# Four passages of a two-block kernel: GpSimd in VectorE's place for the sum of squares of the new residual

### Which function is being tuned?

```python
def rms_norm(x, gain):
    xf = x.astype(jnp.float32)
    y = xf * lax.rsqrt(jnp.mean(jnp.square(xf), -1, keepdims=True) + EPS)
    return (y * gain.astype(jnp.float32)).astype(x.dtype)

def first_block(x, ...):
    for layer in range(DEPTH):                      # DEPTH = 2
        u = rms_norm(x, norm_gains[layer, 0])
        mix = ab_mixer(u, ...) if layer % 2 == 0 else hgrn2_mixer(u, ...)
        x = x + rms_norm(mix, norm_gains[layer, 1])
        u = rms_norm(x, norm_gains[layer, 2])
        ff = conv_ffn(u, ffn_w_up[layer], ...)
        x = x + rms_norm(ff, norm_gains[layer, 3])
    return x
# reference(...) = second_block(first_block(x, ...), ...); the second block begins with an rms norm of x
```

### Which lines change?

In the four passages `gather` is given to GpSimd. `half_out` gets a GpSimd program of its own that holds nothing else; in `ffn` it follows the work that GpSimd has there already (the products of the two conv halves, and the low parts of two weight tiles). On VectorE the low parts of the two weight tiles then follow the low part of the last slab directly. Semaphores, their values, the order of the sum and the place where TensorE waits are the same. `load_inputs` still gathers on VectorE.

```diff
--- before.py
+++ after.py
@@ -254,13 +254,13 @@
         k = self.k
         k.nc.scalar.activation(out, k.x[:, m, :], ACT.Square).then_inc(self.squared, 1)
 
-    def gather(self, dve, square):
+    def gather(self, eng, tt, square):
         k = self.k
         for m in range(1, KD):
-            dve.wait_ge(self.squared, m + 1)
+            eng.wait_ge(self.squared, m + 1)
             if m > 1:
-                dve.wait_ge(self.gathered, m - 1)
-            k.nc.vector.tensor_tensor(k.rn[:, :], square(0) if m == 1 else k.rn[:, :], square(m), ALU.add).then_inc(self.gathered, 1)
+                eng.wait_ge(self.gathered, m - 1)
+            tt(k.rn[:, :], square(0) if m == 1 else k.rn[:, :], square(m), ALU.add).then_inc(self.gathered, 1)
 
     def root(self, act):
         k = self.k
@@ -394,7 +394,7 @@
                 if m == 3:
                     k.split_low(dve, 1, 2)
                     k.split_low(dve, 2, 3)
-            op.gather(dve, lambda m: k.y[:, m, :])
+            op.gather(dve, nc.vector.tensor_tensor, lambda m: k.y[:, m, :])
             dve.wait_ge(loaded, 16)
             ch = Chain(dve, maxed)
             ch.link(nc.vector.tensor_tensor(t[:, 0, :], l0, l1, ALU.max))
@@ -652,6 +652,10 @@
             op.split_high(act, 1)
             op.root(act)
 
+        @block.gpsimd
+        def _(pool):
+            op.gather(pool, nc.gpsimd.tensor_tensor, lambda m: mx[:, m, :])
+
         @block.vector
         def _(dve):
             for s in range(2):
@@ -685,7 +689,6 @@
                 op.low(dve, m - 1)
                 add(m)
             op.low(dve, KD - 1)
-            op.gather(dve, lambda m: mx[:, m, :])
             for j in range(2):
                 op.split_low(dve, j)
     k.count({s: 2 for s in range(4)}, split=4, uncounted=2)
```

### Where does the old version spend its time?

One profiled execution on the slowest core, in us unless ns is written; L12 is line 12 of the kernel. 1 busy time (PEld: TensorE's weight loads), 2 busy tenths in 40 slices (PEclk: granted clock), 3 DMA queues, 4 the chain that ended last, 5 costly groups with the idle time before them and its releaser, 6 DMA issues. The chain is left out here.

```text
span 1758.3 us, 23786 instructions
## 1 busy us (share of the span) xinstructions
PE 1694.6 (96%) x8312; PEld 1385.9 (79%) x8312; DVE 1082.2 (62%) x1690; ACT 852.2 (48%) x1456; POOL 433.6 (25%) x334
## 2 busy tenths in 40 slices
PE   7999999999999999899999999999999989999997
PEld 5787887878888888778888887888888876777775
DVE  5636454377666643588788858766663367887353
ACT  5657545454333332456555645433332255365573
POOL 0444454201111100125654630111110012232232
PEclk9999999999999999999999999999999999999999
DMA  5321111222222223311211212222223223121121
GB/s 207 114 72 73 37 37 67 73 78 97 96 98 97 90 98 98 115 48 61 72 61 61 73 48 80 96 99 96 95 85 106 96 96 112 48 84 61 48 73 48
DMA packets 40516, 144.78 MB, mean 82 GB/s; under 512 B 4578, under 2 KB 4834, under 8 KB 39924
## 3 DMA queue, kind: packets, MB, share of 16 engines
q1 hardware_dynamic: 40436, 143.72, 23.7%
HBM read 141.57 MB, written 2.13 MB: 82 GB/s over the span
## 5 line engine op out<-in xcount | busy, mean ns | idle before, releaser
L187 PE MATMUL bank<-u_high,w_high 128*128 128x512 f32 x1580 | 644.6, 408 | 11.5 <-DVE m_on L1940 3.2
L189 PE MATMUL bank<-u_high,w_low 128*128 128x512 f32 x1580 | 618.8, 392 | 0.0
L188 PE MATMUL bank<-u_low,w_high 128*128 128x512 f32 x1580 | 617.0, 390 | 0.0
L187 PEld LDWEIGHTS bank<-u_high,w_high 128*128 128x128 f32 x1580 | 298.4, 189 | 82.3 <-issue 24.1
L189 PEld LDWEIGHTS bank<-u_high,w_low 128*128 128x128 f32 x1580 | 297.1, 188 | 64.7
L188 PEld LDWEIGHTS bank<-u_low,w_high 128*128 128x128 f32 x1580 | 298.3, 189 | 59.0 <-issue 4.1
L151 ACT ACTIVATE w_high<-w_ring 128x1024 fp32r<-128x1024 f32 x233 | 244.1, 1053 | 200.4 <-PE bank L189 176.6
L160 DVE TENSOR_TENSOR w_low<-w_ring,w_high 128x1024 fp32r<-128x1024 f32 x176 | 220.5, 1257 | 169.4 <-ACT w_high L151 169.2
L160 POOL TENSOR_TENSOR w_low<-w_ring,w_high 128x1024 fp32r<-128x1024 f32 x57 | 136.6, 2407 | 449.6 <-ACT w_high L151 449.5
L881 ACT ACTIVATE conv_up<-bank,col_sb 128x512 f32<-128x512 f32 x88 | 68.6, 779 | 270.6 <-DVE bank L936 270.6
L996 POOL TENSOR_TENSOR hidden<-conv_up 128x512 f32 x44 | 58.1, 1322 | 492.3 <-DVE conv_up L947 373.8
(11 more groups left out here) (420 smaller groups left out, 2289.9 us busy)
## 6 DMA issues: line engine op xcount, KB each, us to landing
w_ring<-ffn_up SPq DMA_DIRECT2D x88, 512.0 KB, 3.5
w_ring<-ffn_down SPq DMA_DIRECT2D x44, 512.0 KB, 3.4
w_ring<-c_in SPq DMA_DIRECT2D x32, 512.0 KB, 3.5
w_ring<-g_in SPq DMA_DIRECT2D x16, 512.0 KB, 3.5
w_ring<-m_in SPq DMA_DIRECT2D x12, 512.0 KB, 7.2
w_ring<-fox_in SPq DMA_DIRECT2D x12, 512.0 KB, 4.8
w_ring<-dsa_in SPq DMA_DIRECT2D x12, 512.0 KB, 3.4
w_ring<-ab_out SPq DMA_DIRECT2D x8, 512.0 KB, 4.0
```

What stands on the lines that cost most here:

```text
L187: nc.tensor.matmul(out, a[0], b[0], start=start, stop=False)
L188: nc.tensor.matmul(out, a[0], b[1], start=False, stop=False)
L189: return nc.tensor.matmul(out, a[1], b[0], start=False, stop=stop)
```

### How fast was the old version?

| what | value |
|---|---|
| three timed executions | 1760.64 to 1762.17 us, median 1761.88 |
| the profiled execution, its own time | 1760.09 us |
| its span | 1758.3 us |
| TensorE busy (matmuls) | 1694.6 us, 96% |
| VectorE busy | 1082.2 us, 62% |
| ScalarE busy | 852.2 us, 48% |
| GpSimd busy | 433.6 us, 25% |
| mean granted TensorE clock | 0.993 |

### What was expected?

TensorE was taken to set the pace in the four passages. Its idles, 0.27 + 0.23 + 0.33 + 0.27 = 1.10 us, were to go: 1761.88 - 1.10 = 1760.8 us, range 1758.8 to 1762.4.

### Faster or slower?

Run time went up by 0.96%.

The changed kernel takes 1778.7 us, the median of 4 runs (1777.84 to 1779.05), against 1761.26 us (1760.19 to 1762.17, 4 runs) for the kernel before: ratio 1.0096, 95% interval 1.0083 to 1.011. It is 17.4 us slower where 1.1 us less was forecast.

What follows compares the result with a forecast made beforehand.

Steps and rivals of the forecast that it cites:

- GpSimd keeps up and ends long before TensorE asks: First passage: GpSimd's adds, 1.32 us each against 2.14 between squares, end near 390 us, some 4 us before TensorE asks.
- The four idle times of 0.27, 0.23, 0.33 and 0.27 us: TensorE's waits at the matmul with the ones, one a passage; all go, saving 1.10 us undiminished to the end.
- TensorE sets the pace of the passage: In the passages TensorE works without idling, VectorE ahead of it; VectorE's freed 5.5 us a passage buys nothing.
- The other side: In the passages GpSimd and VectorE hold each other up; GpSimd 1.5 us late gives about 1767 us; slower 0.03.

### Why was the prediction wrong?

The main cause of the measured 17.4 us: in each passage (the end of a mixer or feed-forward, four in all) six of VectorE's adds to the residual are held up by GpSimd's adds and take 1.78 instead of 0.68 us, because both of their inputs lie in SBUF while GpSimd reads SBUF. With that taken away for four of the six (one input of the adds of slabs 4 to 7 in PSUM, GpSimd's work untouched) the kernel took 1761.25 us against 1761.24 of the kernel before; the two adds that stayed held cost 2.2 us a passage, less than the 3.0 us of room that VectorE has there. "The matmul with the ones" below is the one with which TensorE sums the squares over the channels.

Point by point:

- **GpSimd keeps up and ends long before TensorE asks.** It kept up: its adds took a median of 1.33 us, against 1.32 forecast, and TensorE never waited for the sum. The forecast end near 390 us, some 4 us before TensorE asks, did not hold, since the squares themselves came later: in the first passage the last add ended at 397.71 us, 1.08 us before the matmul with the ones at 398.79.
- **The four idle times of 0.27, 0.23, 0.33 and 0.27 us in front of the matmul with the ones go.** They went, in the changed kernel and in the two runs that were back at the old speed (adds from PSUM, and memsets in place of GpSimd's adds). In the run with adds from PSUM two passages took 20.8 us instead of the 21.18 before. The forecast 1.1 us, 0.06%, is below what the comparison with adds from PSUM resolves (interval 0.9985 to 1.0004), and how long TensorE runs on its lower level at the start of a passage moves more than that: with memsets in place of GpSimd's adds, a passage that began at full clock took 19.4 us from its first product to the matmul with the ones, and one with 0.65 in its first 8 us took 21.8.
- **TensorE sets the pace of the passage, and nothing but the seven adds changes on VectorE.** This is the step that failed. The sum had no term for VectorE's own work beside a busy GpSimd. A slab on VectorE and ScalarE went from 2.14 to 3.24 us, six times over: 6 x 1.10 = 6.6 us. TensorE needs 12 matmuls of 0.227 us, 2.7 us, for a slab in four tiles, so it caught up with VectorE and waited for it, 2.25 us for the last slab.
- **The other side was named, but with the wrong one being late.** The prediction let the two engines hold each other up, and then asked only whether GpSimd would be late for TensorE, found 4 us of room and gave it 3 in 100. The one held was VectorE, and the path behind VectorE had less room: before, the last low part ended 15.74 us into the passage, and TensorE, 2.17 us of matmuls before the ones, would have needed it at 18.74. That is 3.0 us of room against 6.6 us of delay.

The sum that should have been made, for one passage: 6.6 us later, less 3.0 of room, less the 0.27 us gained, is 3.3 us. The first passage, from its first product to the matmul with the ones, took 24.54 - 21.18 = 3.36 us more. Four of them are 13.4 us. The other three passages took 1.57, 0.82 and 1.21 us more than the first one did, 3.6 us together: behind the wait of 2.2 to 2.3 us for the last slab the clock fell to the lower level in these three (mean granted clock 0.54, 0.70 and 0.61 from there to the matmul with the ones, matmuls 0.43 us apart), and stayed full in the first. Up to the end of that wait all four passages take the same 22.36 to 22.37 us, so the 3.6 us lie behind it. In the third and the fourth the first matmuls behind the wait still run at the full pace, and the slow ones begin 1.3 and 0.8 us behind its end. 13.4 + 3.6 = 17.0 us, of 17.4 between the medians. With GpSimd adding other data, and with the adds as `scalar_tensor_tensor`, it was the same: 24.5 us in the first passage, 25.8 to 26.1 in the others. What makes the clock fall in three passages and not in the first was not tried and stays open.

The trace of before held the warning. In the feed-forward GpSimd multiplies two slabs of 128x512 while VectorE goes on, and the timeline has both cases within a microsecond:

```profile
417.33 0.69 DVE L936 TENSOR_TENSOR bank<-bank,root_in 128x512 f32<-128x512 f32 x1
417.68 1.29 POOL L996 TENSOR_TENSOR hidden<-conv_up 128x512 f32 x1 [4.70 <-DVE conv_up L947]
417.93 2.13 DVE L160 TENSOR_TENSOR w_low<-w_ring,w_high 128x1024 fp32r<-128x1024 f32 x1
```

The split L160 reads two tensors from SBUF, takes 1.22 us as a rule (the median of 176) and here 2.13, ending 1.09 us after GpSimd's end at 418.97. L936 reads one input from PSUM. It starts first, and GpSimd's instruction, which starts 0.34 us before its end, is not held: 1.29 us, against a mean of 1.32. Looking only at this pair, or at the mean of L160 (1257 ns), hides the delay; the maximum of a group's durations shows it. It goes the other way as well, when VectorE is first:

```profile
803.85 0.84 POOL L1323 TENSOR_TENSOR c_X<-c_q,c_dif 128x256 f32<-128x256 f32 x1
...
804.64 1.18 POOL L1322 TENSOR_TENSOR c_X<-c_k,c_dif 128x256 f32<-128x256 f32 x1
...
805.15 1.75 DVE L160 TENSOR_TENSOR w_low<-w_ring,w_high 128x1024 fp32r<-128x1024 f32 x1
...
805.79 1.72 POOL L1323 TENSOR_TENSOR c_X<-c_q,c_dif 128x256 f32<-128x256 f32 x1
```

The split comes behind GpSimd's L1322 and is held: it ends 1.08 us after it, as in the case above. GpSimd's next operation, L1323, starts while VectorE's split runs: it takes 1.72 us, where the same one two places earlier took 0.84, and ends 0.61 us after VectorE's. The Trainium skill has this as a rule: "SBUF — State Buffer", section "Who interferes with whom", states that a VectorE instruction with two SBUF inputs contends with a GpSimd instruction that reads SBUF and not with one that only writes it. The same page of the Trainium skill, section "Summary: rules for kernel authors", says that the second one to issue fully blocks until the first finishes. The runs agree: 1.78 us with two SBUF inputs beside an add, 0.68 us beside a memset, and 0.68 us with one input in PSUM. The held add ends 0.55 us after GpSimd's, so most of its 0.68 us comes after GpSimd's end.

### What carries over to other kernels?

Before work moves to GpSimd, list VectorE's instructions in the same stretch that read two tensors from SBUF. Add to each that starts behind GpSimd's the part of GpSimd's duration that is still to run, and hold the sum against the room on the path through VectorE, not only on GpSimd's. This estimate is a little high: here it gives 1.33 - 0.11 = 1.22 us an add, and 1.10 were measured. In a trace, look at the longest duration of a group beside its median, since waiting for the other engine shows as a longer instruction and not as idle time. If the move is wanted all the same, leave one of VectorE's inputs in PSUM where it comes from there anyway; here this brought the kernel back to its old time (1761.25 us against 1761.24), not below it.

### What did the runs show of the hardware?

- VectorE's add of 128x512 with both inputs in SBUF: 0.68 us alone, 1.76 to 1.79 us when it starts 0.11 us behind a GpSimd add of 1.33 us, on the same data or other. It ends 0.55 us after GpSimd does. The whole delay lies inside the instruction's reported duration.
- The same add as a `scalar_tensor_tensor`: 1.78 us (one run). With one input in PSUM: 0.68 us. Beside a GpSimd memset of 0.96 us: 0.68 us.
- A passage that waits 2.2 to 2.3 us once, with TensorE busy before and after, lost 0.8 to 1.6 us more to the lower clock in three of four passages (mean granted clock 0.54 to 0.70 from the wait to the matmul with the ones), and nothing in the first (1.00). The two other kernels with held adds show the same pattern.
